# A hardware loop over pairs of MLP groups on TensorE, and the RMS factor rebuilt in every group

## What was changed

TensorE's four written-out groups become a hardware loop of FG // 2 = 2 passes with two groups in its body, so the wait values depend on the loop counter as well. The ones x acc product, ScalarE's square root and VectorE's reciprocal, done once in a layer for the MLP before, are now done in each of the four groups, from the same sum of squares. ScalarE's loop over the units of the MLP becomes an outer loop over the groups with two inner loops, of 2 and 14 passes, round the square root. N_RMS, which counts square roots in a layer, becomes 6 (was 3), and inv_ready counts FG + 1 in a layer (was 2).

```diff
-        N_RMS = 3
+        N_RMS = 2 + FG
...
-                for g in range(FG):
+                with pe.Fori(0, FG // 2) as pair:
+                  for group in range(2):
+                    g = 2 * pair + group
                     for c in range(4):
                         gemm_chunk(l, Q_MLP + 16 * g + 2 * c, c % 2, 4 + 8 * g + c, x_block,
                                    before_unit=(lambda u: hold(split_ready, l * 36 + 4 + 2 * u + 2)) if c == 0 else None,
-                                   before_last=(lambda: hold(rms_ready, l * N_RMS + 2)) if (g, c) == (0, 1) else None)
-                        if (g, c) == (0, 0):
-                            hold(half_free, l * CHUNKS + 6)
+                                   before_last=(lambda: hold(rms_ready, l * N_RMS + g + 2)) if c == 1 else None)
+                        if c == 0:
+                            hold(half_free, l * CHUNKS + 8 * g + 6)
                             rms_feature(l, 1, 1)
                     for c in range(4):
                         gemm_chunk(l, Q_MLP + 8 + 16 * g + 2 * c, c % 2, 8 + 8 * g + c, hid_block,
...
-                with act.Fori(1, 3) as i:
-                    upper_halves(l, Q_MLP + i)
-                rms_root(l, 1, ps[:, 7, 0:TOK], rroot[:, :])
-                with act.Fori(3, 16 * FG + 1) as i:
-                    upper_halves(l, Q_MLP + i)
+                with act.Fori(0, FG) as g:
+                    with act.Fori(1, 3) as i:
+                        upper_halves(l, Q_MLP + 16 * g + i)
+                    rms_root(l, 1 + g, ps[:, 7, 0:TOK], rroot[:, :])
+                    with act.Fori(3, 17) as i:
+                        upper_halves(l, Q_MLP + 16 * g + i)
...
-                            rms_root(l, 2, ps[:, 7, 0:TOK], rroot[:, :])
+                            rms_root(l, 1 + FG, ps[:, 7, 0:TOK], rroot[:, :])
...
-                dve.wait_ge(rms_ready, l * N_RMS + 2)
-                V.reciprocal(rfeat[:, :], rroot[:, :]).then_inc(inv_ready, 1)
-                dve.wait_ge(inv_ready, l * 2 + 1)
                 for g in range(FG):
+                    dve.wait_ge(rms_ready, l * N_RMS + g + 2)
+                    V.reciprocal(rfeat[:, :], rroot[:, :]).then_inc(inv_ready, 1)
+                    dve.wait_ge(inv_ready, l * (FG + 1) + g + 1)
                     for c in range(4):
...
-                dve.wait_ge(inv_ready, (l + 1) * 2)
+                dve.wait_ge(inv_ready, (l + 1) * (FG + 1))
```

## The program it belongs to

```python
def rms_norm(x, g):
    y = xf * lax.rsqrt(jnp.mean(xf * xf, axis=-1, keepdims=True) + NORM_EPS)
    return (y * g.astype(jnp.float32)).astype(x.dtype)

    x = x + jnp.concatenate([oa, ob, oc, od], axis=-1) @ w_out
    x = x + jnp.square(jax.nn.relu(rms_norm(x, g_mlp) @ w_up)) @ w_down
    x = x + (ple.astype(x.dtype) @ w_ple) * jax.nn.sigmoid(rms_norm(x, g_ple) @ w_ple_gate)
```

## The kernel as it stood

| what | value |
|---|---|
| median of 3 runs | 3398.85 us (3394.16 to 3404.67) |
| profiled execution, its own time | 3404.67 us |
| its span | 3402.9 us |
| TensorE matmul busy | 3301.3 us (97%) |
| TensorE weight load busy | 2988.7 us (88%) |
| GpSimd busy | 2260.4 us (66%) |
| VectorE busy | 1229.1 us (36%) |
| ScalarE busy | 1130.4 us (33%) |
| instructions on all engines | 60346 |
| DMA packets of the two instruction queues | 176 and 74, 2.88 MB and 0.61 MB |

### Profiler output for the unedited kernel

How to read it: one execution, slowest core, us unless ns; L and a number is a source line. 1 busy time by engine, 2 the same in 40 slices (tenths; PEclk the granted TensorE clock), 3 DMA queues, 4 the chain that set the end, 5 groups by cost and what they waited for, 6 DMA issues and landing times.

```text
span 3402.9 us, 60346 instructions
## 1 busy us (share of the span) xinstructions
PE 3301.3 (97%) x20664; PEld 2988.7 (88%) x20664; DVE 1229.1 (36%) x2231; ACT 1130.4 (33%) x1658; POOL 2260.4 (66%) x2989
## 2 busy tenths in 40 slices
PE   7999999999999999999989999999999999999998
PEld 5777766799999999999977776668999999999998
DVE  4334554552041240323253445546411402304143
ACT  3333332332323333334343332423323332323342
POOL 5655200398898898888875551006988988889885
PEclk9999999999999999999999999999999999999999
DMA  5443322344454544544453433223545545455443
GB/s 149 136 121 110 110 76 80 99 142 151 152 153 151 154 150 155 149 155 140 140 157 113 129 94 109 69 84 109 155 151 154 151 153 152 152 153 151 155 140 121
DMA packets 295722, 453.02 MB, mean 133 GB/s; under 512 B 36336, under 2 KB 111344, under 8 KB 294832
## 3 DMA queue, kind: packets, MB, share of 16 engines
q1 hardware_dynamic: 295328, 448.66, 43.8%
q0 software_dynamic: 144, 0.87, 0.1%
HBM read 435.54 MB, written 14.06 MB: 132 GB/s over the span
## 4 chain that ended last, share of the span: by engine, by line
PE 90%; issue 3%; DVE 2%; ACT 2%; DMA 1%; POOL 1%; SPq 1%; DVEq 0%; POOLq 0%; ACTq 0%
PE ps L706 20%; PE ps L707 20%; PE ps L705 20%; PE ps L803 5%; PE ps L791 5%; PE ps L766 5%; PE ps L769 4%; PE ps L768 3%; PE ps L895 2%; DMA ring<-in_w_in 1%; PE ps L930 1%; PE ps L841 1%; PE ps L899 1%; PE ps L898 1%; PE ps L864 1%
## 5 line engine op out<-in xcount | busy, mean ns | idle before, releaser
L668 POOL TENSOR_TENSOR wlo<-ring,whi 128x256 fp32r<-128x256 f32 x2400 | 1832.1, 797 | 774.7 <-ACT whi L1140 774.7
L1140 ACT ACTIVATE whi<-ring 128x1024 fp32r<-128x1024 f32 x600 | 636.1, 1061 | 1369.5 <-PE ps L707 1356.5
L706 PE MATMUL ps<-xlo,whi 128*128 128x320 f32 x2560 | 795.9, 311 | 0.0
L705 PE MATMUL ps<-xhi,wlo 128*128 128x320 f32 x2560 | 783.9, 306 | 8.3 <-POOL wlo L668 8.3
L707 PE MATMUL ps<-xhi,whi 128*128 128x320 f32 x2560 | 789.3, 308 | 0.0
L707 PE MATMUL ps<-hhi,whi 128*128 128x320 f32 x2176 | 672.2, 309 | 0.0
L705 PE MATMUL ps<-hhi,wlo 128*128 128x320 f32 x2176 | 659.2, 303 | 0.0
L654 POOL TENSOR_TENSOR rlo<-ring,whi 128x256 fp32r<-128x256 f32 (+2 forms) x576 | 424.6, 770 | 323.0 <-ACT whi L1124 322.8
L706 PE MATMUL ps<-hlo,whi 128*128 128x320 f32 x2048 | 629.9, 308 | 0.0
L705 PEld LDWEIGHTS ps<-xhi,wlo 128*128 128x128 f32 x2560 | 484.8, 189 | 9.8 <-issue 9.2
L706 PEld LDWEIGHTS ps<-xlo,whi 128*128 128x128 f32 x2560 | 481.5, 188 | 0.3
(11 more groups left out here) (245 smaller groups left out, 3166.7 us busy)
## 6 DMA issues: line engine op xcount, KB each, us to landing
ring<-in_w_up SPq DMA_DIRECT2D x256, 512.0 KB, 3.7
ring<-in_w_down SPq DMA_DIRECT2D x256, 512.0 KB, 3.6
ring<-in_w_in SPq DMA_DIRECT2D x120, 512.0 KB, 3.6
ring<-in_w_out SPq DMA_DIRECT2D x64, 512.0 KB, 4.0
ring<-in_w_ple_gate SPq DMA_DIRECT2D x64, 512.0 KB, 3.6
xsave<-x SPq DMA_DIRECT2D x8, 640.0 KB, 5.7
x<-xsave SPq DMA_DIRECT2D x8, 640.0 KB, 4.4
ring<-in_w_in SPq DMA_DIRECT2D x16, 288.0 KB, 2.9
```

The source lines that it names most:

```text
L668: last = nc.gpsimd.tensor_tensor(wlo[:, s, c:c + LO_COLS], ring[:, s, c:c + LO_COLS], whi[:, s, c:c + LO_COLS].bitcast(f32), ALU.subtract)
L705: mm(out, lo[:, k, cols], xh, start=start, stop=False)
L706: mm(out, hi[:, k, cols], xl, start=False, stop=False)
L1140: A(whi[:, s, :], ring[:, s, :], ACT.Copy).then_inc(hi_ready, 1)
```

## Timing with the edit

Slower: a run takes 0.52% more time than it did.

| | kernel before | changed kernel |
|---|---|---|
| median, same chip runs | 3401.76 us (3394.16 to 3404.8, 4 runs) | 3421.24 us (3418.11 to 3425.25, 4 runs) |
| ratio, 95% interval | | 1.0052 (1.0034 to 1.0069) |
| span of the profiled execution | 3402.9 us | 3410.4 us |

The change makes the kernel 19.5 us slower, 0.52%. The profiled executions lie only 7.5 us apart. Runs of one kernel scatter by some 10 us, and the profiled execution of the changed kernel is shorter than every timed one of it on record (spans of 3410.8 to 3423.4 us in eight, four of which are in the table), while that of the kernel before is near the top of its four.

A forecast was written before the change was run, and what follows sets the result against it. TensorE was taken to bound the kernel; 3.3 us of products plus 9 us of jumps made 12 us on 3398.85, less a little for partial prefetch: 3410 us, slower by 0.33%, range 3400 to 3425 us.

The forecast's parts named there:

- What bounds the kernel: TensorE in the MLP, busy 217.00 of 217 us at full clock: work added there counts whole, ScalarE and VectorE work hides in slack.
- The term of the six added products: Ones x acc products on TensorE, six more over both layers: 0.55 us each at their place, 3.3 us in all.
- The term of the jumps: TensorE's loop, one jump back per layer: 3 to 4 us plus 1 us of slow matmuls each, 9 us for two.
- The square root's table "should still be loaded": ScalarE's extra square root: 0.53 us, no table load expected, ready before the fourth bank 2.6 us into the chunk, so hidden.
- The square root itself and the reciprocal of 2.15 us: ScalarE's root (0.53 us) and VectorE's reciprocal hide; the latter delays eviction, but that bank half is needed 27.7 us later.
- The two-counter wait values as an upward risk: Waits depending on two loop counters might cost 0.03 us at each of 256 MLP units per layer: 15 us more, 3425 us.
- The scenario of a free loop end: TensorE's loop end is fetched ahead and costs nothing, leaving 3.3 us of products: 3402 us; chance of within 0.3%: 0.44.

## Afterwards

### Why the prediction was right in direction and short in size

**What bounds the kernel, right.** TensorE is busy all through the MLP, so what is added to it is added to the time. The kernel became slower by 19.5 us (3401.76 to 3421.24 us, ratio 1.0052, 1.0034 to 1.0069). 3410 us was forecast, slower by 0.33%, with 3400 to 3425 us as the range.

**The term of the six added products, too low by 3.4 to 4.4 times.** The prediction priced one ones x acc product by the delay at its own place, 0.55 us, and six at 3.3 us. At its place that is true (put into w_down, where nothing follows it, a product cost 0.57 us). What was put at nothing is the stretch behind it. Behind each of six products added alone to the w_up stage TensorE's matmuls ran at a slower pace, 3.54 us a unit for 3.467 us, at full granted clock and without a gap, until w_down begins. That is 24 units, 1.7 us more. In that kernel, with no square root, reciprocal or loop added, the time was 3414.69 us against 3397.74 us, and each product cost 2.3 us in the records, 13.7 us in all. The slow pace behind the added products is the main cause of the measured outcome. With the wait for the square root a product that the slow pace follows costs 2.43 us, 14.6 us for six, of which 10 us are the slow pace (6 x 1.7); so it was with TensorE's loop written out and all else of the change kept. In the changed kernel's own profile the slow pace followed four of the six, which makes 11.2 us. Moved two chunks later, with 8 units of w_up left, a product cost 1.17 us and the kernel was only 0.21% slower.

**The term of the jumps, too high by two times.** A pause of 3 to 4 us and 1 us of slow clock behind it were taken for each jump back, 9 us in all. The pauses were 2.08 and 1.65 us, and the clock stayed up: with TensorE's loop alone, over one group, a turn cost 2.35 and 1.84 us with the chunks on both sides, 4.2 us together. The forecast figure came from a misread line. The chain that ended last has 3.77 us of issue at the turn of the layer loop, but between two entries of ScalarE's sequencer; they are not a pause of TensorE, which at that time waited 12.04 us for VectorE. The two errors partly cancelled, and that the time fell into the range is in part luck: 3.3 + 9 = 12 us was forecast, and the parts sum to between 11.2 + 4.2 + 0.7 = 16.1 us and 14.6 + 4.2 + 1.4 = 20.2 us, with 19.5 us measured (11.6 to 23.5 by the interval). The last term, 0.7 to 1.4 us, is that of the table loads, next.

**The square root's table "should still be loaded", wrong, nearly without cost.** A table load of 1.28 us stands ahead of every square root in the MLP. So it did in the kernel before, at 718.01 us, 1.3 us ahead of its first root there. It makes TensorE's fourth bank late by 0.12 us a group, 0.7 us for the six new ones. ScalarE's nested loops brought 16 more loads at the copies, 22 new ones in all. The first in a layer holds a copy back at the start of the MLP, where TensorE waits for ScalarE's copy and GpSimd's subtraction in turn: the fifth unit's matmuls started 18.2 us after the first in place of 17.5, in layer 1 of the changed kernel and in both layers of the kernel with TensorE's loop written out. That is 0.7 to 1.4 us in all, which the prediction put at nothing. The square root itself and the reciprocal of 2.15 us were hidden, as forecast.

**The two-counter wait values as an upward risk, not seen.** With a loop over one group and no added product, the chunks in the loop, but for those beside the jump, kept 27.73 us, the value of the code written out.

**The scenario of a free loop end, off on both counts.** It gave 3402 us and no change. Had the jumps cost nothing, the products would still have made it slower: with TensorE's loop written out and all else of the change kept, the kernel took 3417.34 us against 3397.74 us, ratio 1.0053.

**What the profile before already had.** In its first group, the only one with a product, 55 us of w_up (741 to 796 us) held 375 matmuls; in the second group (969 to 1024 us) they held 383, with TensorE 100% busy at full clock in both. Only the second group was looked at for the pace. 8 matmuls of 0.144 us in 55 us are 1.15 us, which makes about 1.7 us over the 83 us of w_up behind the product: the missing term.

**What stays open.** Why the pace changes is not settled. A matmul of the rounded kind on other tiles at the same place costs 0.14 us and no slow pace; the same fp32 product in w_down costs 0.57 us and no slow pace. Whether the type or the tiles of the product matter, and which property of the stream on xhi and xlo, wasn't tried. Nor is the product all that decides. Over the profiles of all eight kernels, 28 such products stand in streams on xhi and xlo with no wait for a root that holds up the matmuls behind: 27 were followed by the slow pace, one by the full pace, though the stream had been slow ahead of it. Another 28 have such a wait behind them, of 0.12 to 0.15 us: 21 were followed by the slow pace, 7 by the full one. And the slow pace also came with no product ahead of it, at the start of a stage (in the kernel before, 24 matmuls of the gate took 3.54 us ahead of the gate's product). So a full-fp32 product in this stream was followed by the slow pace in 48 of 56 places, and other disturbances can bring or end it; what tells the cases apart is open. How often the timed runs kept or lost it, no record of theirs shows.

### What to carry to other kernels

Price an instruction that is put into a stream by the stage behind it, not only by the delay at its place: if the kernel has one already, compare the matmuls per microsecond behind it with a stretch that has none. "Busy 100% at full clock" isn't "at its pace"; count the instructions in equal stretches. In such a kernel as this one, if a reduction over partitions in full fp32 has to sit in a stream of fp32r matmuls, put it where few units of the sensitive stream follow, and don't repeat it only to make a loop body uniform.

### What the runs showed of the hardware that was not expected

- The stream of fp32r matmuls on xhi and xlo has two paces at granted clock 1.00, 0.1444 and 0.1474 us a matmul, and keeps either for as long as 24 units of 24 matmuls. A 128x128 by 128x320 product of ones and acc in full fp32 (two matmul records) was followed by the slower one in 27 of 28 places without a wait. In the w_down stream it never was, in six places.
- The slow pace can be lost round a short wait, and mostly isn't: in three groups of the changed kernel's profile the chunks behind the product read 28.16 to 28.18 and then 27.73 us, in the other five 28.67 and then 28.30 us, with a wait of the same size.
- A jump back over the written-out code of one MLP group (about 222 us of matmuls) stopped TensorE for 2.08 and 1.55 us, one over two groups for 2.08 and 1.65 us. The granted clock did not fall behind it (1.00 in the 10 us after the turn with the loop over one group).
- A table load of 1.28 us stood ahead of every square root in the MLP, before the change and after it, though only copies lie between them. A two-pass loop of copies ahead of the root had another at each of its passes (16 in all), a 14-pass loop of copies behind it had none.
